# RWKV head sets of two instead of four, with the next set's preparation emitted between the chain steps of the current set

## The chip, the cores and the metric

One Trainium2 chip, all 8 NeuronCores. The metric is device time in microseconds of the slowest core, the median over the runs of a kernel. Lower is better.

## What is computed

One layer of a streaming encoder: layer norm, a token mixer with two head groups on the same input (windowed attention and RWKV-7), an output projection, layer norm, a convolutional feed-forward part, layer norm. D_MODEL is 2048, four prompt sequences of 2048 frames and eight sampled ones of 32 frames. The change lies in the RWKV-7 group, 16 heads of 64:

```python
def step(S, inp):
    r_t, w_t, k_t, v_t, a_t, b_t = inp
    sa = jnp.einsum('bhij,bhj->bhi', S, a_t)
    S = S * w_t[:, :, None, :] + sa[..., None] * b_t[:, :, None, :] + v_t[..., None] * k_t[:, :, None, :]
    return S, jnp.einsum('bhij,bhj->bhi', S, r_t)
...
o, wkv_last = wkv7_scan(rh, heads(decay), kh, vh, -kk, kk * ah, wkv0.astype(jnp.float32))
mo = jnp.mean(o, -1, keepdims=True)
vo = jnp.mean(jnp.square(o - mo), -1, keepdims=True)
on = ((o - mo) * lax.rsqrt(vo + LNX_EPS)).reshape(B, T, RW_WIDTH) * lp['lnx_g'] + lp['lnx_b']
bonus = jnp.sum(rh * kh * lp['r_k'].astype(jnp.float32), -1, keepdims=True) * vh
rw_out = ((on + bonus.reshape(B, T, RW_WIDTH)) * g).astype(x.dtype)
```

## The kernel before

Each core walks a sequence of 2048 frames in four groups of 512 (`gi` 0 to 3); group 3 has the core's 32 sampled frames too, as segment `s`. Group 0 only carries RWKV state, group 1 gives outputs for its last quarter, groups 2 and 3 run everything, the feed-forward part included. A group is: input norm and transpose, attention (groups 1 to 3), RWKV, output projection with its norm, feed-forward part (groups 2, 3).

RWKV splits the 512 frames into two segments p0 and p1 of 256 and each of these into 4 chunks of 64. A head pair `hp` (8 of them) fills the 128 partitions. Before, the pairs come in two sets of `HS` = 4 (line 790). For a set the kernel emits, in this order:

- **A** (`stageA`, `prep(.., "A")`): the pair's input projections (`rw_inproj`: a weight tile of 128 columns, 16 matmuls of 128x512, then copies and the token shift on ACT and DVE), and some 15 short elementwise steps that hand over between ACT, DVE and POOL, with a few matmuls.
- **B** (`prepB`): small 64x64 matmuls and their copies out of PSUM, a five-level inversion. B of a pair is emitted in lockstep with A of the next pair, so a set of four is A, three times A beside B, and B.
- **the chain** (line 1010 on): p0, p1 (and s) one after the other, chunk after chunk, all pairs of the set in one instruction group. A chunk has four matmul groups: X, copied to `Xb` by ACT; U, copied to `Ub` by DVE; S, added into the state `S32` by DVE and copied to `Sb` by ACT for the next chunk; O, the output, copied to `Osb` by ACT, needed by nobody in the chain. X, U and S hang on each other.
- **the post** (`post`, from line 1090): for each pair and segment with outputs a mean (matmul, ACT copy), square, second mean, Ln and Exp on ACT, a subtraction on POOL, two DVE steps, one ACT step, and a product on POOL into `mixT`. In the kernel before, all pairs and segments of a set go in lockstep, each with buffers of its own (`ptm`).

The order on each engine is the order of emission: every engine has one list of instructions and runs it in that order, with semaphore waits in between. `rr` takes a step of each of its generators in turn, a step being what is emitted up to a `yield`. Tiles live in scopes; a tile that is allocated after a scope has closed waits at its first write for the last use of everything in closed scopes (`grave`).

Weight tiles of the projections go through three slots (`wsl`) by `Prefetch`, whose DMAs are on POOL's list: the DMA of tile i+2 is emitted when tile i is asked for, so it stands on POOL behind all that was emitted for POOL before it. `op` records every instruction at line 202 and `dma` every transfer at line 144, so the profile has these lines for nearly all instructions, and tiles tell them apart.

Of the kernel before, what the change touches and what calls it, by code (L numbers as in the profile page):

```python
# [226 lines left out]
def build(debug=None, ngroups=NG, stop=None):  # L227
# [254 lines left out]
    for gi in range(ngroups):  # L482
# [5 lines left out]
        with scope():  # L488
# [244 lines left out]
            with scope():  # L733
                lor = {sg.name: sb("lor_" + sg.name, [128, 3, sg.T], BF16) for sg in rsegs}
                raws = [{sg.name: sb("raw%d_%s" % (i, sg.name), [128, sg.T + 1]) for sg in rsegs} for i in range(2)]
                t1s = [{sg.name: sb("sht%d_%s" % (i, sg.name), [128, sg.T]) for sg in rsegs} for i in range(2)]
# [38 lines left out]
                lt = {sg.name: sb("lorf_" + sg.name, [128, sg.T]) for sg in rsegs}  # L775
# [12 lines left out]
                HS = 4  # L788
                TMPN = ("xr", "xk", "xv", "sig", "cum", "av", "Pt", "iP", "Pp", "Eh", "tmp", "tmp2", "tmp3", "kkt", "kmod", "bvec")
                for hset in range(8 // HS):  # L790
                    with scope():
                        hps = list(range(hset * HS, (hset + 1) * HS))
                        hsl = slice(hset * HS, (hset + 1) * HS)

                        def per(nm, shape_fn, dt=BF16):
                            return [{sg.name: sb("%s%d_%s" % (nm, i, sg.name), shape_fn(sg), dt) for sg in rsegs} for i in range(HS)]
                        AR = per("AR", lambda sg: [128, sg.nch, 2, 64])
                        W4 = per("W4", lambda sg: [128, sg.nch, 2, 64])
                        K4 = per("K4", lambda sg: [128, sg.nch, 2, 64])
                        Tt = per("Tt", lambda sg: [128, sg.nch, 64])  # L800
                        VT = per("VT", lambda sg: [128, sg.nch, 3, 64])
                        gv = per("gv", lambda sg: [128, sg.T])
                        bon = per("bon", lambda sg: [128, sg.T])
                        PC = {sg.name: sb("PC_" + sg.name, [128, sg.nch, HS]) for sg in rsegs}
                        Osb = {sg.name: sb("Osb_" + sg.name, [128, HS, sg.T]) for sg in rsegs}
                        with scope():
                            tm = {sg.name: {nm: sb("%s_%s" % (nm, sg.name), [128, sg.T]) for nm in TMPN} for sg in rsegs}
                            xb2 = [tm, tm]
                            BK2 = [{sg.name: sb("BK%d_%s" % (i, sg.name), [128, sg.nch, 2, 64], BF16) for sg in rsegs} for i in range(2)]
                            HAT2 = [{sg.name: sb("HAT%d_%s" % (i, sg.name), [128, sg.nch, 3, 64], BF16) for sg in rsegs} for i in range(2)]  # L810
                            Lc2 = [[{sg.name: sb("Lc%d%d_%s" % (j, i, sg.name), [128, sg.nch, 64], BF16) for sg in rsegs} for i in range(2)] for j in range(2)]
                            Wc2 = [[{sg.name: sb("Wc%d%d_%s" % (j, i, sg.name), [128, sg.nch, 64], BF16) for sg in rsegs} for i in range(2)] for j in range(2)]

                            def prep(hi, hp, sg, part):
                                T_, C, nch = sg.T, sg.C, sg.nch
                                n_ = sg.name
                                t = tm[n_]
                                BK, HAT, Lc, Wc = BK2[hi % 2], HAT2[hi % 2], Lc2[hi % 2], Wc2[hi % 2]
                                xs_ = xb2[hi % 2][n_]
                                xr, xk, xv, sig, cum, av = xs_["xr"], xs_["xk"], xs_["xv"], t["sig"], t["cum"], t["av"]  # L820
                                Pt, iP, Pp, Eh, tmp, tmp2, tmp3 = t["Pt"], t["iP"], t["Pp"], t["Eh"], t["tmp"], t["tmp2"], t["tmp3"]
                                kkt, kmod, bvec = t["kkt"], t["kmod"], t["bvec"]
                                lr = lor[n_]
                                ARh, W4h, K4h, Tth, VTh, BKs, HATs = AR[hi][n_], W4[hi][n_], K4[hi][n_], Tt[hi][n_], VT[hi][n_], BK[n_], HAT[n_]
                                hc = slice(hp * 128, (hp + 1) * 128)
                                if part == "B":
                                    yield from prepB(hi, hp, sg, ARh, W4h, K4h, Tth, VTh, BKs, HATs, Lc, Wc)
                                    return
                                pw = bank()
                                op("pe", lambda e: e.matmul(pw[:, 0:T_], lwa[0:64, hc], lr[0:64, 0, :], start=True, stop=True, tile_position=(0, 0)), r=[lwa, lr], w=[pw])  # L830
                                op("act", lambda e: e.activation(sig[:], pw[:, 0:T_], AF.Sigmoid, bias=vec[:, V_W0 + hp:V_W0 + hp + 1]), r=[pw, vec], w=[sig])
                                yield
                                pa = bank()
                                op("pe", lambda e: e.matmul(pa[:, 0:T_], lwa[64:128, hc], lr[64:128, 0, :], start=True, stop=True, tile_position=(64, 0)), r=[lwa, lr], w=[pa])
                                op("act", lambda e: e.activation(av[:], pa[:, 0:T_], AF.Sigmoid, bias=vec[:, V_A0 + hp:V_A0 + hp + 1]), r=[pa, vec], w=[av])
                                yield
                                if sg.out:
                                    pg = bank()

                                    def mmg(e):  # L840
                                        e.matmul(pg[:, 0:T_], lg[:, hc], lr[:, 1, :], start=True, stop=False)
                                        return e.matmul(pg[:, 0:T_], lgb[0:32, hc], lr[0:32, 2, :], start=False, stop=True)
                                    op("pe", mmg, r=[lg, lgb, lr], w=[pg])
                                    op("act", lambda e: e.copy(gv[hi][n_][:], pg[:, 0:T_]), r=[pg], w=[gv[hi][n_]])
                                yield
                                op("dve", lambda e: e.tensor_tensor_scan(cum[:], rmask[:, 0:T_], sig[:], 0.0, ALU.mult, ALU.add), r=[sig, cst], w=[cum])
                                yield
                                op("act", lambda e: e.activation(Pt[:], cum[:], AF.Exp, scale=-C0), r=[cum], w=[Pt])
                                op("act", lambda e: e.activation(iP[:], cum[:], AF.Exp, scale=C0), r=[cum], w=[iP])
                                op("pool", lambda e: e.tensor_tensor(tmp[:], cum[:], sig[:], ALU.subtract), r=[cum, sig], w=[tmp])  # L850
                                yield
                                op("act", lambda e: e.activation(Pp[:], tmp[:], AF.Exp, scale=-C0), r=[tmp], w=[Pp])
                                cum3 = v3(cum[:], C)
                                op("dve", lambda e: e.tensor_tensor(v3(tmp2[:], C), cum3, cum3[:, :, C - 1:C].to_broadcast([128, nch, C]), ALU.subtract), r=[cum], w=[tmp2])
                                yield
                                op("act", lambda e: e.activation(Eh[:], tmp2[:], AF.Exp, scale=C0), r=[tmp2], w=[Eh])
                                op("act", lambda e: e.activation(PC[n_][:, :, hi:hi + 1], cum3[:, :, C - 1:C], AF.Exp, scale=-C0), r=[cum], w=[PC[n_]])
                                op("act", lambda e: e.activation(tmp3[:], xk[:], AF.Square, scale=vec[:, V_KK + hp:V_KK + hp + 1]), r=[xk, vec], w=[tmp3])
                                yield
                                pn = bank()  # L860
                                op("pe", lambda e: e.matmul(pn[:, 0:T_], bones, tmp3[:], start=True, stop=True), r=[cst, tmp3], w=[pn])
                                op("act", lambda e: e.activation(tmp3[:], pn[:, 0:T_], AF.Ln, bias=1e-18, scale=1.0), r=[pn], w=[tmp3])
                                yield
                                op("act", lambda e: e.activation(tmp3[:], tmp3[:], AF.Exp, scale=-0.5), r=[tmp3], w=[tmp3])
# [119 lines left out]
                            def inproj3(hi, hp):  # L984
                                xx = xb2[hi % 2]
                                if need_r:
                                    rw_inproj(3 + hp * 3 + 0, {n_: xx[n_]["xr"] for n_ in xx})
# [520 lines left out]
```

How the kernel before makes its waits and increments, by code:

```python
    def _needs(self, eng, reads, writes):  # L90
        need = {}
        wd = self.waited[eng]
        def add(kc):
            k, c = kc
            if k[0] == "E" and k[1] == "pe" and eng == "pe":
                return
            if wd.get(k, 0) >= c:
                return
            if need.get(k, 0) < c:
                need[k] = c
        for b in reads:
            if b.w is not None:
                add(b.w)
        for b in writes:
            if b.w is not None:
                add(b.w)
            for k, c in b.r.items():
                add((k, c))
        st = self.streams[eng]
        for k, c in need.items():
            wd[k] = c
            sem = self.sems[k]
            st.append(lambda e, sem=sem, c=c: e.wait_ge(sem, c))
# [9 lines left out]
    def op(self, eng, fn, reads=(), writes=()):  # L124
# [3 lines left out]
        c = self.count[key]  # L128
        sem = self.sems[key]
        rec = _Rec()
        fn(rec)
        calls = rec.calls
        self.streams[eng].append(lambda e, calls=calls, sem=sem: _replay(e, calls).then_inc(sem, 1))
        self.ninst[eng] += 1
        self._mark(key, c, reads, writes)
# [14 lines left out]
    def finish(self):  # L150
        fin = {}
        for k, c in self.final:
            fin[k] = max(fin.get(k, 0), c)
        for k, c in fin.items():
            sem = self.sems[k]
            self.streams["sp"].append(lambda e, sem=sem, c=c: e.wait_ge(sem, c))
        streams = self.streams
        with self.nc.Block() as block:
            @block.tensor
```

## Time and profile before

| | us |
|---|---|
| median of the runs (2) | 4397.82 |
| the two runs | 4347.3 and 4448.34 |
| the profiled execution, its own time | 4304.47 |
| its span, slowest core (6) | 4302.4 |
| spans of the eight cores | 4271.2 to 4302.4 |
| granted TensorE clock, mean per core | 0.727 to 0.731 |

All rows below are of core 6. Names with `pb` are PSUM banks. A window's row gives its edges and its length, then busy time and instruction count of each engine, then the granted TensorE clock as a share of full speed (1.00 is 2.4 GHz, 0.50 is 1.2 GHz), the DMA share and GB/s. "PE" is matmuls, "PEld" weight loads.

### The profile page before, as it was taken

The numbers are of one execution on the slowest core, as the hardware profiler recorded it, in microseconds if no ns is written. First come the engines' busy times: TensorE is split into PE (matmuls) and PEld (weight loads), VectorE is DVE, ScalarE is ACT, GpSimd is POOL, SyncE is SP. The second block draws the span as 40 slices with busy tenths as digits, with TensorE's granted clock in tenths as the row PEclk, the third lists the DMA queues.
The fourth block names the chain that finished last, engine by engine and source line by source line (L and its number), as shares of the span: only waits on it lengthen the run. The fifth ranks groups of instructions, "written<-read, shape, count | busy, mean of one in ns | idle before, by whom it ended". The sixth has DMA issues, their size and how long they took to land.

```text
span 4302.4 us, 78623 instructions; the slowest of 8 cores (4271.2 to 4302.4 us)
## 1 busy us (share of the span) xinstructions
PE 2740.5 (64%) x26744; PEld 1535.4 (36%) x26744; DVE 1947.2 (45%) x4728; ACT 1606.4 (37%) x3990; POOL 623.7 (14%) x980
## 2 busy tenths in 40 slices
PE   1656266564267657465999914776576708888893
PEld 0334124343142434332544403245345304333341
DVE  3434334342344444323566654444344124566656
ACT  2646236462213545412323221256454124322321
POOL 0323013130001322200101000032221100000000
PEclk9656576675566667577999957576665859998896
DMA  3200242113222102137778723031020334655651
GB/s 73 49 15 18 58 80 38 23 29 60 73 52 40 31 16 36 19 61 134 122 139 141 134 78 69 2 54 18 16 35 7 79 69 84 116 88 93 117 104 43
DMA packets 59175, 270.34 MB, mean 63 GB/s; under 512 B 10144, under 2 KB 13120, under 8 KB 48864
## 3 DMA queue, kind: packets, MB, share of 16 engines
q0 software_dynamic: 47136, 232.35, 31.0%
q1 hardware_dynamic: 11648, 32.98, 2.2%
q8 instruction: 221, 3.62, 0.3%
q14 instruction: 170, 1.39, 0.1%
HBM read 487.98 MB, written 9.65 MB: 116 GB/s over the span
## 4 chain that ended last, share of the span: by engine, by line
PE 41%; ACT 18%; DVE 16%; issue 13%; DMA 7%; POOL 3%; DVEq 1%; ACTq 1%; SPq 0%; POOLq 0%
PE pb L202 41%; DVE acc_u L202 4%; ACT acc_u L202 3%; DMA wos_u<-w_out 2%; ACT hT_u L202 2%; DVE R_u L202 2%; DVE hT_u L202 2%; DMA wsl_u<-w_up 2%; DMA wab_u<-w_att 2%; DVE Ub_u L202 1%; ACT xnb_u L202 1%; ACT L202 1%; DVE st_l_u L202 1%; DMA wsl_u<-w_rw 1%; DVE st_in_u L202 1%
## 5 line engine op out<-in xcount | busy, mean ns | idle before, releaser
L202 PE MATMUL pb<-hT_u,wsl_u 128*128 128x512 bf16 (+1 forms) x6256 | 1084.2, 331 | 99.7 <-DMA wsl_u<-w_rw 38.8
L202 PEld LDWEIGHTS pb<-hT_u,wsl_u 128*128 128x128 bf16 x6256 | 486.8, 100 | 651.9 <-issue 196.7
L202 PE MATMUL pb<-wds_u,actT_u 128*128 128x512 bf16 (+1 forms) x1584 | 405.3, 411 | 85.6 <-ACT Ub_u L202 77.3
L202 DVE SCALAR_TENSOR_TENSOR acc_u<-Ub_u,cvw_u,acc_u 128x512 f32<-128x512 f32 (+1 forms) x528 | 308.7, 585 | 192.4 <-ACT acc_u L202 164.3
L202 PE MATMUL pb<-cb_u,xnb_u 128*128 128x128 bf16 (+1 forms) x432 | 47.8, 300 | 425.3 <-ACT xnb_u L202 425.3
L202 ACT COPY Ub_u<-pb 128x512 f32<-128x512 f32 (+1 forms) x264 | 116.4, 441 | 455.6 <-PE pb L202 374.0
L202 PEld LDWEIGHTS pb<-wds_u,actT_u 128*128 128x128 bf16 (+1 forms) x1584 | 154.6, 102 | 314.5 <-issue 174.4
L202 DVE TENSOR_TENSOR R_u<-pb,R_u 128x512 f32<-128x512 f32 (+1 forms) x360 | 248.5, 690 | 37.2 <-DVE R_u L202 1.4
L144 POOL DMA_DIRECT2D wsl_u<-w_up x176 | 92.9, 529 | 1054.5 <-PE pb L202 1048.9
L202 ACT ACTIVATE acc_u<-Ub_u,cvb_u,cvw_u 128x512 f32<-128x512 f32 (+1 forms) x264 | 179.5, 680 | 168.8 <-DVE Ub_u L202 167.4
L202 PE MATMUL pb<-Tt_p_u,Lc_p_u 64*64 64x64 bf16 x2560 | 128.7, 236 | 165.2 <-ACT Lc_p_u L202 109.9
L202 DVE TENSOR_TENSOR Tt_p_u<-pb,Tt_p_u 128x256 bf16<-128x256 f32 x320 | 129.3, 421 | 218.0 <-PE pb L202 208.0
L202 PE MATMUL pb<-wos_u,mixT_u 128*128 128x512 bf16 (+1 forms) x640 | 157.3, 403 | 102.9 <-DMA wos_u<-w_out 102.9
L202 PEld LDWEIGHTS pb<-cb_u,xnb_u 128*128 128x128 bf16 (+1 forms) x432 | 41.8, 141 | 431.4 <-issue 431.4
L202 PE MATMUL pb<-tmp_p_u,cst_u 128*128 128x256 f32 x208 | 107.8, 670 | 129.3 <-ACT tmp_p_u L202 77.2
L202 DVE TENSOR_SCALAR hT_u<-pb,vec_u 128x128 bf16<-128x128 f32 (+1 forms) x216 | 87.0, 403 | 222.9 <-ACT hT_u L202 204.2
L202 PEld LDWEIGHTS pb<-Tt_p_u,Lc_p_u 64*64 64x64 bf16 x2560 | 98.6, 141 | 193.3 <-issue 190.6
L202 PE MATMUL pb<-wab_u,hT_u 128*128 128x256 bf16 (+1 forms) x816 | 114.1, 309 | 53.7 <-DMA wab_u<-w_att 51.3
L202 ACT ACT_TABLE_LOAD x77 | 98.8, 1283 | 130.5 <-DVE mv_l_u L202 82.9
L202 DVE COPY raw_p_u<-carry_p_u 128x1 f32<-128x1 f32 x200 | 30.0, 150 | 258.1 <-ACT raw_p_u L202 257.7
L144 POOL DMA_DIRECT2D wsl_u<-w_rw x100 | 55.0, 552 | 629.9 <-PE pb L202 626.4
L202 PE MATMUL pb<-Lc_p_u,Wc_p_u 64*64 64x64 bf16 x2560 | 125.0, 235 | 30.5 <-ACT Wc_p_u L202 22.2
(291 smaller groups left out, 4950.4 us busy)
## 6 DMA issues: line engine op xcount, KB each, us to landing
wsl_u<-w_up POOLq DMA_DIRECT2D x176, 512.0 KB, 6.3
wsl_u<-w_rw POOLq DMA_DIRECT2D x100, 512.0 KB, 5.7
wds_u<-w_dn POOLq DMA_DIRECT2D x22, 2048.0 KB, 15.6
wos_u<-w_out POOLq DMA_DIRECT2D x12, 2048.0 KB, 15.9
xt_u<-xseq SPq DMA_DIRECT2D x16, 1024.0 KB, 5.0
wab_u<-w_att POOLq DMA_DIRECT2D x15, 1024.0 KB, 9.9
y_main<-R_u SPq DMA_DIRECT2D x8, 1024.0 KB, 3.9
g2bc_u<-ln2g SPq DMA_DIRECT2D x2, 1024.0 KB, 11.6
```

Of the source, the lines that this page charges most:

```text
L144: self.streams[eng].append(lambda e, o=out_ap, i=in_ap, sem=sem: e.dma_start(out=o, in_=i).then_inc(sem, 16))
L202: r = getattr(e, name)(*a, **k)
```

## The change

`HS` becomes 2, so a group has four sets (`NSET`). The tiles that a set hands to its chain are allocated twice (`SLOT`) and used in turn, outside of any scope inside RWKV; the chain's `Sb`, `Xb`, `Ub` are per slot too. To make room, `raws` and `t1s` have one buffer in place of two, `lt` shares the buffer of `t1s`, `tmp3` shares that of `tmp2`, and `ptm` is one set of tiles for all pairs. A set's preparation (`stageAB`) and its chain with post (`chainpost`) are generators now. The first set's preparation is emitted alone. Then, for set k, the loop emits three steps of the preparation of set k+1 and one step of the chain of set k, until the preparation has ended, and then what is left of chain and post of set k. The last set's chain and post are emitted alone. The chain yields after X, U and S, and the post goes pair after pair.

```diff
-                raws = [{sg.name: sb("raw%d_%s" % (i, sg.name), [128, sg.T + 1]) for sg in rsegs} for i in range(2)]
-                t1s = [{sg.name: sb("sht%d_%s" % (i, sg.name), [128, sg.T]) for sg in rsegs} for i in range(2)]
+                raws = [{sg.name: sb("raw%d_%s" % (i, sg.name), [128, sg.T + 1]) for sg in rsegs} for i in range(1)] * 2
+                t1s = [{sg.name: sb("sht%d_%s" % (i, sg.name), [128, sg.T]) for sg in rsegs} for i in range(1)] * 2
...
-                lt = {sg.name: sb("lorf_" + sg.name, [128, sg.T]) for sg in rsegs}
+                lt = t1s[0]
...
-                HS = 4
-                TMPN = ("xr", "xk", "xv", "sig", "cum", "av", "Pt", "iP", "Pp", "Eh", "tmp", "tmp2", "tmp3", "kkt", "kmod", "bvec")
-                for hset in range(8 // HS):
-                    with scope():
+                HS = 2
+                NSET = 8 // HS
+                CHAIN_EVERY = 3
...
+                SLOT = [alloc_set(0), alloc_set(1)]
...
+                ptm1 = {sg.name: {nm: sb("%s_%s" % (nm, sg.name), [128, sg.T]) for nm in ("osq", "msb", "tq")} for sg in rsegs}
+
+                def rr_gen(gens):
+                    gens = list(gens)
+                    while gens:
+                        for g_ in list(gens):
+                            try:
+                                next(g_)
+                            except StopIteration:
+                                gens.remove(g_)
+                        yield
+
+                def make_set(hset):
+                    D_ = SLOT[hset % 2]
...
+                    ptm = [ptm1 for _ in range(HS)]
...
+                        Pt, iP, Pp, Eh, tmp, tmp2, tmp3 = t["Pt"], t["iP"], t["Pp"], t["Eh"], t["tmp"], t["tmp2"], t["tmp2"]
...
-                            rr([stageA(0, hps[0])])
-                            for hi, hp in enumerate(hps):
-                                gl = [prep(hi, hp, sg, "B") for sg in rsegs]
-                                if hi + 1 < HS:
-                                    gl = [stageA(hi + 1, hps[hi + 1])] + gl
-                                rr(gl)
+                    def stageAB():
+                        yield from rr_gen([stageA(0, hps[0])])
+                        for hi, hp in enumerate(hps):
+                            gl = [prep(hi, hp, sg, "B") for sg in rsegs]
+                            if hi + 1 < HS:
+                                gl = [stageA(hi + 1, hps[hi + 1])] + gl
+                            yield from rr_gen(gl)
+
+                    def chainpost():
...
                                 op("dve", lambda e: e.tensor_tensor(S32[:, hsl, :], S32[:, hsl, :], PC[n_][:, c, :].unsqueeze(2).to_broadcast([128, HS, 64]), ALU.mult),
                                    r=[S32, PC[n_]], w=[S32])
+                                yield
                                 pU = bank()
...
                                 op("dve", lambda e: e.tensor_copy(Ub[:].rearrange("p h i -> p (h i)"), pU[:, 0:HS * 64]), r=[pU], w=[Ub])
+                                yield
                                 pS = bank()
...
                                     op("act", lambda e: e.copy(Sn[:], S32[:, hsl, :]), r=[S32], w=[Sn])
+                                yield
                                 pO = bank()
...
-                            rr([post(hi, hp, sg) for hi, hp in enumerate(hps) for sg in rsegs if sg.out])
+                        for hi, hp in enumerate(hps):
+                            yield from rr_gen([post(hi, hp, sg) for sg in rsegs if sg.out])
...
+                sets_ = [make_set(k_) for k_ in range(NSET)]
+                rr([sets_[0][0]()])
+                for k_ in range(NSET):
+                    cp_ = sets_[k_][1]()
+                    if k_ + 1 < NSET:
+                        ab_ = sets_[k_ + 1][0]()
+                        cnt_ = 0
+                        cp_done = ab_done = False
+                        while not (cp_done and ab_done):
+                            if not ab_done:
+                                try:
+                                    next(ab_)
+                                except StopIteration:
+                                    ab_done = True
+                            cnt_ += 1
+                            if not cp_done and (ab_done or cnt_ % CHAIN_EVERY == 0):
+                                try:
+                                    next(cp_)
+                                except StopIteration:
+                                    cp_done = True
+                    else:
+                        rr([cp_])
```

## Rows read from the trace of the kernel before

**Rows 1.** The page: busy time and share of each engine over the span.

```profile
PE 2740.5 (64%) x26744; PEld 1535.4 (36%) x26744; DVE 1947.2 (45%) x4728; ACT 1606.4 (37%) x3990; POOL 623.7 (14%) x980
```

**Rows 2.** Windows (columns first): a set in preparation, and its middle, by group.

```profile
core 6: us, PE busy (x) PEld busy (x) DVE busy (x) ACT busy (x) POOL busy (x), PEclk, DMA share, GB/s
285.10:425.70 140.60, 89.34 (x1443) 57.48 (x1440) 59.05 (x153) 89.31 (x248) 44.99 (x61) 0.66 0.12 21
325.30:390.00 64.70, 43.34 (x720) 28.08 (x720) 28.54 (x77) 44.56 (x126) 22.17 (x30) 0.68 0.11 20
...
818.90:983.80 164.90, 103.22 (x1489) 63.49 (x1488) 72.31 (x190) 96.22 (x265) 50.33 (x71) 0.69 0.19 33
870.20:947.40 77.20, 54.94 (x762) 33.16 (x764) 35.84 (x97) 48.51 (x135) 24.53 (x34) 0.70 0.17 29
...
1582.20:1756.90 174.70, 110.25 (x1504) 67.58 (x1504) 78.91 (x206) 97.30 (x270) 53.80 (x75) 0.66 0.18 32
1633.30:1718.90 85.60, 60.12 (x773) 35.44 (x770) 39.36 (x106) 49.04 (x136) 26.22 (x36) 0.66 0.15 26
...
3077.30:3278.80 201.50, 133.87 (x1832) 88.34 (x1832) 92.83 (x306) 115.90 (x393) 61.33 (x106) 0.63 0.16 28
3135.20:3233.80 98.60, 70.85 (x948) 46.15 (x948) 45.61 (x155) 58.32 (x200) 30.32 (x52) 0.66 0.14 23
```

**Rows 3.** Windows: chain (groups 0, 2, 3) and post (groups 1 to 3).

```profile
425.70:460.30 34.60, 13.58 (x320) 11.05 (x320) 10.20 (x24) 6.27 (x17) 0.00 (x0) 0.50 0.01 2
...
1018.40:1033.70 15.30, 7.50 (x16) 5.02 (x16) 7.22 (x16) 7.58 (x20) 5.78 (x8) 0.61 0.00 0
...
1756.90:1791.50 34.60, 18.90 (x513) 16.44 (x514) 10.21 (x24) 8.22 (x25) 0.00 (x0) 0.50 0.01 2
1791.50:1814.80 23.30, 8.99 (x32) 6.93 (x32) 13.74 (x32) 14.85 (x41) 12.46 (x16) 0.72 0.00 1
...
3278.80:3319.50 40.70, 22.84 (x557) 18.96 (x558) 11.45 (x27) 9.22 (x27) 0.00 (x0) 0.50 0.04 9
3319.50:3349.90 30.40, 14.22 (x69) 12.02 (x68) 16.27 (x49) 17.71 (x61) 14.56 (x24) 0.67 0.05 10
```

**Rows 4.** Chain of work that ended last, one chunk (start us, us, what).

```profile
1762.73 0.38 ACT Xb_u L202
...
1763.25 0.44 PE pb L202 x8
...
1763.78 0.44 DVE Ub_u L202
...
1764.35 0.65 PE pb L202 x16
```

**Rows 5.** Groups by form: ACT and DVE at 512 columns.

```profile
L202 ACT COPY Z_u<-pb 128x512 f32<-128x512 f32 x18 | 10.6, 586 | 216.1 <-PE pb L202 216.1
...
L202 DVE TENSOR_TENSOR R_u<-pb,R_u 128x512 f32<-128x512 f32 x320 | 221.3, 692 | 33.1 <-DVE R_u L202 1.4 <-PE pb L202 0.7
```

**Rows 6.** Windows: A alone, A beside B, B alone, all in group 2.

```profile
1596.40:1617.50 21.10, 8.64 (x27) 4.26 (x28) 7.82 (x12) 10.92 (x30) 12.63 (x17) 0.60 0.00 0
1673.40:1699.10 25.70, 15.29 (x298) 11.24 (x292) 14.20 (x32) 16.64 (x50) 12.59 (x17) 0.54 0.01 1
1741.70:1756.90 15.20, 11.77 (x320) 10.55 (x320) 8.28 (x22) 9.16 (x32) 0.00 (x0) 0.50 0.02 4
```

**Rows 7.** Groups by form in the post of group 1, second set.

```profile
L202 PE MATMUL pb<-Osb_p_u,bones_u 128*128 128x256 f32 x8 | 3.8, 651 | 0.7 <-ACT Osb_p_u L202 0.7
...
L202 POOL TENSOR_TENSOR mixT_u<-osq_p_u,gv_p_u 128x256 bf16<-128x256 f32 x4 | 2.9, 720 | 3.1 <-DVE osq_p_u L202 2.6
```

**Rows 8.** Chain of work that ended last, between two sets of group 2.

```profile
1581.55 0.49 POOL mixT_u L202
...
1582.15 5.15 DMA wsl_u<-w_rw
...
1587.54 4.92 PE pb L202 x16
```

More of the change, by code:

```diff
@@ new lines, in build, with alloc_set, per @@
+                HS = 2
+                NSET = 8 // HS
+                CHAIN_EVERY = 3
+                TMPN = ("xr", "xk", "xv", "sig", "cum", "av", "Pt", "iP", "Pp", "Eh", "tmp", "tmp2", "kkt", "kmod", "bvec")
+                def alloc_set(par):
+                    def per(nm, shape_fn, dt=BF16):
+                        return [{sg.name: sb("%s%d%d_%s" % (nm, par, i, sg.name), shape_fn(sg), dt) for sg in rsegs} for i in range(HS)]
+                    d = {}
+                    d["AR"] = per("AR", lambda sg: [128, sg.nch, 2, 64])
+                    d["W4"] = per("W4", lambda sg: [128, sg.nch, 2, 64])
+                    d["K4"] = per("K4", lambda sg: [128, sg.nch, 2, 64])
+                    d["Tt"] = per("Tt", lambda sg: [128, sg.nch, 64])
+                    d["VT"] = per("VT", lambda sg: [128, sg.nch, 3, 64])
+                    d["gv"] = per("gv", lambda sg: [128, sg.T])
+                    d["bon"] = per("bon", lambda sg: [128, sg.T])
+                    d["PC"] = {sg.name: sb("PC%d_%s" % (par, sg.name), [128, sg.nch, HS]) for sg in rsegs}
+                    d["Osb"] = {sg.name: sb("Osb%d_%s" % (par, sg.name), [128, HS, sg.T]) for sg in rsegs}
+                    d["Sb"] = [sb("Sb0_%d" % par, [128, HS, 64], BF16), sb("Sb1_%d" % par, [128, HS, 64], BF16)]
+                    d["Xb"] = sb("Xb%d" % par, [128, HS, 64], BF16)
+                    d["Ub"] = sb("Ub%d" % par, [128, HS, 64], BF16)
+                    return d
@@ new lines, in build @@
+                SLOT = [alloc_set(0), alloc_set(1)]
+                tm = {sg.name: {nm: sb("%s_%s" % (nm, sg.name), [128, sg.T]) for nm in TMPN} for sg in rsegs}
+                xb2 = [tm, tm]
+                BK2 = [{sg.name: sb("BK%d_%s" % (i, sg.name), [128, sg.nch, 2, 64], BF16) for sg in rsegs} for i in range(2)]
+                HAT2 = [{sg.name: sb("HAT%d_%s" % (i, sg.name), [128, sg.nch, 3, 64], BF16) for sg in rsegs} for i in range(2)]
+                Lc2 = [[{sg.name: sb("Lc%d%d_%s" % (j, i, sg.name), [128, sg.nch, 64], BF16) for sg in rsegs} for i in range(2)] for j in range(2)]
@@ new lines, in build @@
+                Wc2 = [[{sg.name: sb("Wc%d%d_%s" % (j, i, sg.name), [128, sg.nch, 64], BF16) for sg in rsegs} for i in range(2)] for j in range(2)]
+                ptm1 = {sg.name: {nm: sb("%s_%s" % (nm, sg.name), [128, sg.T]) for nm in ("osq", "msb", "tq")} for sg in rsegs}
[8 more added lines that the diff above has]
+                        yield
@@ new lines, in chainpost, with post @@
+                        for hi, hp in enumerate(hps):
+                            yield from rr_gen([post(hi, hp, sg) for sg in rsegs if sg.out])
+                    def post(hi, hp, sg):
+                        T_, n_ = sg.T, sg.name
+                        osq, msb, tq = ptm[hi][n_]["osq"], ptm[hi][n_]["msb"], ptm[hi][n_]["tq"]
+                        O_ = Osb[n_]
+                        cs = slice(sg.off, sg.off + T_)
+                        pm = bank()
+                        op("pe", lambda e: e.matmul(pm[:, 0:T_], bones64[:], O_[:, hi, :], start=True, stop=True), r=[bones64, O_], w=[pm])
+                        op("act", lambda e: e.copy(msb[:], pm[:, 0:T_]), r=[pm], w=[msb])
+                        yield
+                        op("act", lambda e: e.activation(osq[:], O_[:, hi, :], AF.Square), r=[O_], w=[osq])
+                        op("dve", lambda e: e.tensor_tensor(tq[:], msb[:], msb[:], ALU.mult), r=[msb], w=[tq])
+                        yield
+                        pq = bank()
+                        op("pe", lambda e: e.matmul(pq[:, 0:T_], bones64[:], osq[:], start=True, stop=True), r=[bones64, osq], w=[pq])
+                        op("dve", lambda e: e.tensor_tensor(tq[:], pq[:, 0:T_], tq[:], ALU.subtract), r=[pq, tq], w=[tq])
+                        yield
+                        op("act", lambda e: e.activation(tq[:], tq[:], AF.Ln, bias=LNX_EPS, scale=1.0), r=[tq], w=[tq])
+                        op("pool", lambda e: e.tensor_tensor(osq[:], O_[:, hi, :], msb[:], ALU.subtract), r=[O_, msb], w=[osq])
+                        yield
+                        op("act", lambda e: e.activation(tq[:], tq[:], AF.Exp, scale=-0.5), r=[tq], w=[tq])
+                        op("dve", lambda e: e.tensor_tensor(osq[:], osq[:], tq[:], ALU.mult), r=[osq, tq], w=[osq])
+                        yield
+                        op("act", lambda e: e.activation(osq[:], osq[:], AF.Identity, scale=vec[:, V_XG + hp:V_XG + hp + 1], bias=vec[:, V_XB + hp:V_XB + hp + 1]),
+                           r=[osq, vec], w=[osq])
+                        op("dve", lambda e: e.tensor_tensor(osq[:], osq[:], bon[hi][n_][:], ALU.add), r=[osq, bon[hi][n_]], w=[osq])
+                        yield
+                        op("pool", lambda e: e.tensor_tensor(mixT[:, 8 + hp, cs], osq[:], gv[hi][n_][:], ALU.mult), r=[osq, gv[hi][n_]], w=[mixT])
+                        yield
```

415 lines of the change are left out of this document (183 added, 232 removed).

## The prediction

> **What bounds the kernel now.** I first read the page. Matmuls are busy for 64% of the span, DVE for 45%, ACT for 37% [rows 1]; nothing is saturated, so the order of the work and its waits set the time, and the slices show that each stage has its own limit. Next I laid the timeline of groups 0 to 3 beside the code. The edges of the stretches below are the start of the first inversion tile (`Tt`) of each head pair, the start of `Sb` of the first chunk, and the end of the last `mixT` product. The windows between these edges show the reader four things.
>
> First, a set's preparation: 140.6, 164.9, 174.7 and 201.5 us in groups 0 to 3 [rows 2]. In its middle, where A of a pair runs beside B of the pair before, ACT is busy 49.0 of 85.6 us and PE 60.1 in group 2; handovers in lockstep fill the rest. Second, the chain: 34.6 us for eight chunks, with DVE busy 10.2 us and ACT 8.2, that is, pure latency, and the granted clock is 0.50 (1.2 GHz) all through [rows 3]. Third, the post: 15.3 us for four units (pair times segment) in group 1, 23.3 for eight in group 2, 30.4 in group 3 with the four small `s` units [rows 3]. Fourth, POOL's list between two sets: the weight DMA starts behind the last `mixT` product at 1582.15, takes 5.15 us, and its 16 matmuls follow at 1587.54 [rows 8]. So chain plus post are exposed twice per group, and they are what the change wants to cover: in group 2 twice 57.9 = 116 us.
>
> All changed work is in RWKV; the output projection and the feed-forward part keep theirs.
>
> **What the emission order really covers.** I counted steps. The preparation of a set of two gives 54: 18 for A of the first pair, 18 for A beside B, 18 for B alone. One chain step comes after every third, so 18 steps. A chunk has three, so 6 of 8 chunks are placed inside a preparation; 2 chunks and the whole post follow it. This holds for three of four sets. The fourth set's chain and post are alone. No post lies beside a preparation in the order of the lists.
>
> **Term 1, preparation.** Before, a set is A, A beside B three times, B. After, the same four pairs take A, A beside B, B twice. The stretch "total minus middle" of rows 2 is just one such short set: the middle holds two of the three overlapped periods, those that are followed by another projection. Its price is 140.6-64.7 = 75.9, 164.9-77.2 = 87.7, 174.7-85.6 = 89.1, 201.5-98.6 = 102.9 us. Two of them in place of one long set: 151.8-140.6 = 11.2, then 10.5, 3.5 and 4.3 us, sum 29.5. There are two long sets per group: **+59 us** [rows 2]. The end points of this term are 0 (if an A without a B neighbour is that much quicker than I read) and twice the value.
>
> **Term 2, chain.** A chunk took 34.6/8 = 4.3 us with four pairs [rows 3]. With two, each instruction is half as wide but as many follow each other. PE: 16 matmuls took 0.65 us and 8 took 0.44 [rows 4], so X and S save 0.21 each, and U, from 8 to 4, half of that. ACT: 0.373 at 256 columns (the 0.38 of rows 4) against 0.586 at 512 [rows 5], so 0.107 for going to 128, twice on the path. DVE: 0.425 (the 0.44 of rows 4) against 0.692, so 0.133, twice. Together 0.53+0.21+0.27 = 1.0: **3.3 us a chunk**, 32 chunks in place of 16. Alone, eight chunks are 26.4 us.
>
> What does a chunk cost when it is placed in a preparation? The trace has no such case. Nearest is B beside A: A alone takes 21.1 us, B alone 15.2, both together 25.7 [rows 6]; B's 15.2 us cost 4.6 there, 30% of their length. The lower bound is 0; the upper is the full 3.3, since every list runs in order: an ACT copy of X stands in front of the next elementwise step of A and waits for its matmuls, and so do all behind it, on which DVE and POOL wait in turn. I take 40%, a bit over B's share, because a chain step waits on three engines in turn and a third of the steps fall into B alone, where PE and ACT are the path. Per overlapped set 6 x 3.3 x 0.4 = 7.9 us, then 2 x 3.3 = 6.6 us in the open. Per group 3 x (7.9+6.6) + 26.4 = 69.9, against 2 x 34.6 = 69.2 before: +0.7 in each of groups 0 to 2. In group 3 the `s` chunk took 40.7-34.6 = 6.1 us; at 3.3/4.3 it is 4.7, four times in the open: 69.9+18.8 = 88.7 against 81.4, +7.3. Sum **+9 us**: doubling the number of chunks eats what is hidden.
>
> **Term 3, post.** Of four units in 15.3 us, each costs PE twice 3.8/4 = 0.94 us (both means) and POOL 0.72 in the tail [rows 7], 2.6 in all. So two units take 15.3-5.2 = 10.1, and one takes 7.5. The second pair shares `ptm1` and can only take its means (2 x 0.94 and a copy of 0.37, 2.3 us; for one unit 1.3) under the tail of the first. Two pairs: 17.9 us in group 2, 13.7 in group 1; in group 3 an `s` unit adds (30.4-23.3)/4 = 1.8, so 21.5. Four sets against two: 54.8-30.6 = 24, 71.6-46.6 = 25, 86.0-60.8 = 25. **+74 us**. This stays in the open, because the next A needs its third weight tile, and the DMA of it is behind the last product on POOL, as now [rows 8]. If the first stage of the second pair were not covered it would be 9 sets x 2 us more; if the two pairs overlapped fully it would be 9 x 7 less (11 and 10 us a set).
>
> **Edits at nothing.** Single `raws` and `t1s`: a tile's copies and shift are some 3 us on ACT and DVE, under the 4.92 us of the next tile's matmuls [rows 8]; with that cover gone the excess per tile would be their handover, below 1 us on 100 tiles. `lt` on `t1`, `tmp3` on `tmp2`: the sharer comes later on the same engine anyway. Closed scopes gone: the wait of `xr` on the last `mixT` product goes, but the DMA wait on the same product is later and stays.
>
> **Sum.** 59+9+74 = +142 us on the profiled execution's 4304.5, so 4446.5, +3.3%. Its span is 2 us below its own time and 93 below the median of the runs, 4397.8. I put the same difference on the median: **4540 us**.
>
> A rule of the skill speaks for the change. The Trainium skill, "Perfetto Trace Analysis", section Optimization Strategy, says that interleaving regimes with different most-contended engines may help. Rows 3 and 6 agree in part: the chain has idle engines, and B beside A shows such a gain. By that rule the 12 x 7.9 us of hidden chain would fall to near 0 and the sum to +47. Against it stands the same skill, "TensorE: Matmul & The Clock Gate", Architectural detail: it calls ACT and DVE strict FIFO. By that alone the sum would go towards the upper bound. I go by rows 6.
>
> **The rivals.**
> *Chain for nothing.* All overlapped chunks vanish in idle time: 142-95 = +47 us, 4445. For it: ACT is busy only 10.9 of 21.1 us in A alone [rows 6]. Against: those gaps are handovers that queued chain steps lengthen. A variant has the same size: the clock, 0.50 in the chain and 0.66 in the preparation [rows 2, 3], rises because matmuls lie closer. PE is busy 89, 103, 110 and 134 us in a preparation of groups 0 to 3 [rows 2], 873 us over two sets each; if half of it is on the path, a fifth more clock gives 437 x (1-1/1.2) = 73 us, +69 us in all.
> *Chain at full price.* Each placed chunk costs 3.3: 12 x 6 x 3.3 x 0.6 = +143 more, so +285, 4683. For it: in-order lists. Against: B's 30%.
> *Posts go under the next A (faster).* The mechanism: POOL's DMA wait is not what holds the next A; its projections and elementwise steps run on while the post's handovers leave gaps. Price: nine of twelve posts vanish, 3 x (13.7+17.9+21.5) = 159 us, and with the chain for nothing 142-159-95 = -112, 4286. It decides from the point where over 47 us of post are hidden on top of a free chain. For it: two projection tiles already start before a post ends. Against: rows 8.
> *The change doesn't do what it says* is half built into the forecast: no post and a quarter of the chain are not overlapped.
>
> **How the numbers follow.** Forecast 57% (own range +90 to +210), chain for nothing or clock 20%, full price 15%, faster 8%. A measurement here tells about 2% (88 us) from no change. Slower by more: 0.57 x 0.93 + 0.15 = 0.68. Within: 0.20 and the rest of the forecast = 0.24. Faster by more: 0.08. The range leaves out about half of the faster case and the top of the full price: 4380 to 4660; its low end also has room for terms 1 and 3 at their lower ends.
>
> **What would show it.** Right: chunk spacing in an open chain near 3.3 us; of eight `Xb` copies of a set six lie before the next set's first `mixT`, and two follow closely; two post bursts per set with 7 to 8 us between their ends in group 2; the first weight DMA of the next set right behind the last `mixT`. Preparations with chain steps about 8 us longer than the first one of a group. RWKV of group 2 about 500 us where it was about 465. Wrong: preparations lengthened by under 2 us or over 15; projections of the next set starting well before the last product; a clock clearly over 0.66 in RWKV; or a difference outside RWKV.

## The result, and the profile after

The changed kernel takes 4432.77 us (median of 11 runs) against 4305.78 us for the kernel before (median of 10 runs on the same chip). The ratio is 1.0217, with a 95% interval of 1.0165 to 1.0268: slower, by 2.2%. The interval lies clear of no change, but not clear of 2%. In some executions the cores of one die show a lower granted clock and the time is some per cent longer; the ratios leave these out on both sides and the medians do not, so the text goes by ratios, and rows and sums of instruction times come from cores without it. The median of 4397.82 us shown ahead of the prediction stood on two runs 101 us apart (4347.3 and 4448.34); the lowest of the ten is 4304.55.

The page of the changed kernel: busy time and share of each engine, and the shares of the chain that ended last. It answers [rows 1].

```profile
PE 2837.1 (64%) x26559; PEld 1575.9 (36%) x26744; DVE 1987.9 (45%) x4926; ACT 1647.0 (37%) x4164; POOL 623.7 (14%) x980
...
PE 41%; ACT 17%; DVE 17%; issue 13%; DMA 8%; POOL 2%; DVEq 1%; ACTq 1%; SPq 0%; POOLq 0%
```

Nothing is fuller than before. DVE has 198 more instructions and ACT 174 more, for 41 us more of busy time each: twice as many chain steps at half the width. The profiled execution took 4420.8 us. The span and the granted clock of its cores:

```profile
core 0: 4384.0 us, clock 0.722
core 1: 4358.6 us, clock 0.722
core 2: 4365.3 us, clock 0.720
core 3: 4385.2 us, clock 0.720
core 4: 4419.0 us, clock 0.701
core 5: 4396.9 us, clock 0.704
core 6: 4406.9 us, clock 0.712
core 7: 4385.2 us, clock 0.711
```

The rows of this kernel come from core 2. Windows of core 2 (columns as in [rows 2]): four preparations with chain steps placed in them (groups 0 to 3), what is open behind the third of these (two chunks, then the post), the last chain of group 2 and its post, and the last posts of groups 1 and 3.

```profile
357.60:438.20 80.60, 47.89 (x838) 31.87 (x837) 35.13 (x94) 47.99 (x136) 21.90 (x29) 0.65 0.04 8
923.10:1012.60 89.50, 55.09 (x893) 35.36 (x892) 41.11 (x114) 52.45 (x148) 24.86 (x34) 0.68 0.14 25
1590.80:1686.20 95.40, 59.96 (x943) 39.42 (x941) 45.10 (x122) 54.03 (x154) 27.36 (x39) 0.65 0.19 35
3094.40:3202.40 108.00, 70.79 (x1103) 49.29 (x1103) 52.13 (x170) 63.16 (x215) 32.08 (x55) 0.64 0.17 31
1686.20:1692.60 6.40, 3.25 (x65) 2.69 (x66) 1.75 (x6) 1.53 (x7) 0.00 (x0) 0.50 0.00 0
1692.60:1709.30 16.70, 12.31 (x31) 6.63 (x32) 7.39 (x16) 7.93 (x21) 5.94 (x9) 0.54 0.01 1
1824.40:1850.40 26.00, 12.09 (x257) 9.62 (x258) 7.99 (x26) 5.69 (x25) 1.49 (x2) 0.50 0.01 2
1850.40:1867.30 16.90, 7.64 (x16) 4.58 (x16) 7.39 (x16) 8.04 (x21) 5.87 (x8) 0.50 0.00 0
1056.60:1071.10 14.50, 4.43 (x8) 2.18 (x8) 3.31 (x8) 4.49 (x11) 2.78 (x4) 0.50 0.00 1
3396.90:3415.70 18.80, 9.67 (x33) 7.58 (x33) 8.84 (x25) 9.58 (x31) 6.87 (x12) 0.59 0.08 17
```

Windows of the same core that count only the instructions on `Xb`, for the third of these preparations and the open stretch right behind it (columns: PE, PEld and ACT busy, then clock and DMA).

```profile
1590.80:1686.20 95.40, 1.93 (x24) 1.35 (x24) 1.62 (x6) 0.65 0.19 35
1686.20:1692.60 6.40, 0.63 (x8) 0.42 (x8) 0.53 (x2) 0.50 0.00 0
```

Six copies of X on ACT (x6) lie in the preparation and two behind it, as counted from the emission order. Eight chunks alone take 26.0 us, 3.25 each. The granted clock is 0.50, that is 1.2 GHz, in an open chain as before [rows 3], and 0.64 to 0.68 in the preparations, where it was 0.63 to 0.69 [rows 2]: placing matmuls of the chain there did not raise it. In the posts it is lower than before, 0.50 to 0.59 where it was 0.61 to 0.72 [rows 3]; what that cost was not worked out.

The chain of work that ended last, one open chunk of core 2 (start us, us, what), which answers [rows 4]:

```profile
1838.61 0.27 ACT Xb_u L202
...
1839.02 0.33 PE pb L202 x4
...
1839.45 0.30 DVE Ub_u L202
...
1839.89 0.44 PE pb L202 x8
...
1840.42 0.30 DVE S_p_u L202
...
1840.80 0.31 ACT Sb_u L202
```

Each step that [rows 4] shows is shorter now, none is halved. Between two sets of group 2, in place of [rows 8]:

```profile
1708.62 0.49 POOL mixT_u L202
...
1709.22 5.25 DMA wsl_u<-w_rw
1714.48 0.25 issue
1714.72 4.02 PE pb L202 x20
```

Where the time went shows best in the RWKV stretch of each group, from its first `sig` to the issue of the first weight of the output projection (in group 0 to the next group's input tile). Means of cores 0 to 3, in us, worked out from the instruction times of the two traces; "rest" is the span without these four stretches:

| | g0 | g1 | g2 | g3 | sum | rest |
|---|---|---|---|---|---|---|
| before | 335.2 | 413.1 | 454.3 | 528.4 | 1731.0 | 2556.1 |
| after | 349.9 | 445.1 | 472.0 | 547.7 | 1814.7 | 2558.5 |
| difference | +14.7 | +32.0 | +17.7 | +19.3 | **+83.7** | +2.4 |

The whole difference lies in RWKV. The forecast had +142 there.

The same stretches can be cut into parts without a gap, which gives the terms of the forecast one by one. A set's preparation ends with the last copy of ACT into `VT`, its chain with the last addition into the state, its post with the last `mixT` product; what lies inside a preparation is counted as preparation. Sums over the four groups, means of cores 0 to 3, us. Two experiments of the next section stand beside: the changed kernel without overlap, and the kernel before with sets of two.

| | preparation | chain in the open | post | rest | sum |
|---|---|---|---|---|---|
| before | 1305.0 | 284.6 | 139.8 | 1.7 | 1731.0 |
| before with sets of two | 1352.0 | 428.8 | 168.2 | 1.5 | 1950.5 |
| changed, without overlap | 1353.0 | 421.4 | 199.1 | 1.5 | 1974.9 |
| changed | 1424.0 | 190.1 | 199.1 | 1.5 | 1814.7 |

### The profile page after: what moved, and what is told of

Read it like the earlier page. It is cut to its first block, busy times and chain, and to the rows that moved or that the text cites. A ratio compares the mean times of both kernels' runs of the same rounds, so it can differ in the third digit from the quotient of the medians.

```text
span 4419.0 us, 79530 instructions; the slowest of 8 cores (4358.6 to 4419.0 us)
## 1 busy us (share of the span) xinstructions
PE 2837.1 (64%) x26559; PEld 1575.9 (36%) x26744; DVE 1987.9 (45%) x4926; ACT 1647.0 (37%) x4164; POOL 623.7 (14%) x980
## 4 chain that ended last, share of the span: by engine, by line
PE 41%; ACT 17%; DVE 17%; issue 13%; DMA 8%; POOL 2%; DVEq 1%; ACTq 1%; SPq 0%; POOLq 0%
PE pb L202 41%; DVE acc_u L202 4%; ACT acc_u L202 3%; DMA wsl_u<-w_up 2%; DMA wos_u<-w_out 2%; DVE R_u L202 2%; ACT hT_u L202 2%; DVE hT_u L202 2%; ACT xnb_u L202 1%; DVE st_l_u L202 1%; DVE Ub_u L202 1%; DVE st_in_u L202 1%; DMA wab_u<-w_att 1%; ACT L202 1%; ACT tmp_p_u L202 1%
## 5 line engine op out<-in xcount | busy, mean ns | idle before, releaser
L202 PE MATMUL pb<-hT_u,wsl_u 128*128 128x512 bf16 (+1 forms) x6124 | 1121.8, 342 | 77.1 <-DMA wsl_u<-w_up 35.4
L202 PEld LDWEIGHTS pb<-hT_u,wsl_u 128*128 128x128 bf16 x6256 | 502.8, 102 | 660.5 <-issue 373.8
L202 PE MATMUL pb<-wds_u,actT_u 128*128 128x512 bf16 (+1 forms) x1548 | 416.6, 427 | 50.9 <-ACT Ub_u L202 38.2
L202 DVE TENSOR_TENSOR Tt_p_u<-pb,Tt_p_u 128x256 bf16<-128x256 f32 x320 | 130.2, 421 | 168.2 <-PE pb L202 156.9
L202 PE MATMUL pb<-Sb_u,AR_p_u 64*64 64x64 bf16 x512 | 47.0, 238 | 145.4 <-ACT Sb_u L202 125.4
```

Source lines behind the costliest of these rows:

```text
L202: r = getattr(e, name)(*a, **k)
```

## The experiments

For the stretches of the experiments the sum of the four groups is given in the same manner, against 1731.0 before and 1814.7 after, from one profiled execution each: of cores 0 to 3, or of cores 4 to 7 where the text says so. The cores of one execution differ by 2 to 9 us in this sum, so differences of a few us carry nothing.

**What is hidden: no overlap.** The changed kernel, with chain and post behind each preparation.

```diff
-                CHAIN_EVERY = 3
+                CHAIN_EVERY = 1000
```

> The changed kernel, but no chain step is emitted between preparation steps (every 1000th step in place of every 3rd), so the 18 chain steps of three sets per group stand in the open. My theory (a placed chunk costs about 2 us less than its 3.3 in the open; six chunks in 12 sets): the changed kernel plus 12 x 6 x 2.2 = about +160 us, and the preparation stretches of group 2 shrink from 95 to about 89 us. Rival 'chain at full price': no difference to the changed kernel. Rival 'chain for nothing': +240 us.

Measured: ratio 1.0585 (1.0477 to 1.0693); sum 1974.9, which is +160 against after, as expected, and +244 against before. Windows of group 2 (core 4): two preparations without chain steps, a chain, a post.

```profile
1700.60:1788.90 88.30, 53.94 (x752) 33.84 (x750) 40.05 (x104) 50.32 (x137) 27.35 (x38) 0.64 0.20 37
1831.30:1919.10 87.80, 52.22 (x750) 33.09 (x748) 40.31 (x104) 49.63 (x136) 26.27 (x37) 0.68 0.14 25
1919.10:1945.30 26.20, 12.11 (x257) 9.60 (x258) 7.00 (x24) 5.57 (x24) 0.00 (x0) 0.50 0.01 2
1945.30:1962.10 16.80, 8.07 (x28) 4.91 (x28) 8.21 (x18) 8.51 (x23) 5.89 (x8) 0.60 0.01 1
```

So the overlap does its work: it hides 160 us. 72 chunks are placed (6 in each of 12 sets), so each saves 160/72 = 2.2 of its 3.2 us and costs 1.0, or 31%. The table of parts agrees: 231 us of chain leave the open and the preparations grow by 71, which is 31%. Single pairs of preparations scatter around that: in group 2 it is 95.4 us with six chunks and 88 without, 1.2 a chunk or 38%. Without overlap, then, the other half of the change (sets of two pairs, with their posts one after the other) costs +244 us.

**The half sets alone.** The kernel before with short sets and nothing else.

```diff
-                HS = 4
+                HS = 2
```

> The kernel before with sets of two in place of four and nothing else (scopes, double buffers, posts of a set in lockstep). Terms 1 and 2 without any hiding: preparation +59, chain 32 chunks of 3.3 against 16 of 4.3: 4 x (4 x 26.4 - 69.2) + 8 = +154, posts of two pairs in lockstep against four: 10.1 to 15.3 each, about +35: some +250 us on the kernel before. If sets of two cost little by themselves (rival: the loss comes from the interleaving), the difference is under 100 us.

Measured: ratio 1.0533 (1.0352 to 1.0713); sum 1950.5, +219.5. Windows of group 2 (core 4): preparation, chain, post.

```profile
1576.00:1667.00 91.00, 53.25 (x737) 33.17 (x736) 39.67 (x102) 48.59 (x134) 27.32 (x38) 0.62 0.20 36
1667.00:1692.90 25.90, 11.95 (x256) 9.46 (x256) 6.81 (x24) 5.61 (x23) 0.00 (x0) 0.50 0.01 2
1692.90:1706.20 13.30, 12.38 (x53) 7.08 (x48) 7.62 (x19) 8.86 (x24) 5.71 (x9) 0.88 0.01 2
```

The expectation was 30 us high. The ratio is uncertain by 1.8 points either way, but it is clear of 1, and short sets by themselves cost about 220 us in the profiled execution. Here the two pairs of a post go together and take 13.3 us, where one after the other they take 16.8. That is the difference to the +244 of the run above: in the table of parts the posts are 31 us dearer one after the other (199.1 against 168.2), the chain in the open is 7 us cheaper, and the preparations are equal to 1 us.

**The edits priced at nothing.** The kernel before with one buffer each for `raws` and `t1s`, `lt` on `t1s`, and `tmp3` on `tmp2`.

```diff
-  raws = [... for i in range(2)]
-  t1s = [... for i in range(2)]
+  raws = [... for i in range(1)] * 2
+  t1s = [... for i in range(1)] * 2
-  lt = {sg.name: sb("lorf_" + sg.name, ...)}
+  lt = t1s[0]
```

> The kernel before with only the memory savings of the change: one raws and one t1s buffer, lt on t1s, tmp3 on tmp2. My theory: 0 us (within 5), all hidden under the projections' matmuls. Rival: the handover per weight tile shows, 100 tiles x 0.5 to 1 us = +50 to +100 us.

Measured: ratio 1.0018 (0.9984 to 1.0052); sum 1737.7, +6.7. The ratio shows no difference. The sum is a little over the 5 us that were allowed and far below the +50 to +100 of the rival.

**More overlap: a chain step after every preparation step.**

```diff
-                CHAIN_EVERY = 3
+                CHAIN_EVERY = 1
```

> The changed kernel with a chain step after every preparation step in place of every third: all 40 steps of chain and post lie inside the 54 of the preparation. My theory (post and last two chunks are in the open because of the emission order alone): they cost the preparation some 40% of their 24 us in its place, in 12-3 sets with posts and 3 without: about -110 us against the changed kernel, so near the kernel before or 1% faster. Rival 'it is the serial post, wherever it stands, and POOL's list': post products on POOL stand in front of the preparation's POOL steps, so the preparation grows by the full 17 us: no gain.

Measured: the lowest of 6 runs is 4350.8 us, 38 below the lowest of the changed kernel (4388.83); there is no ratio for it. The sum on cores 4 to 7 is 1776.6, also 38 less; −110 was expected. Windows of core 4, from the end of one preparation to the end of the next, chain and post included:

```profile
1582.50:1695.30 112.80, 76.71 (x1042) 47.76 (x1041) 52.56 (x144) 62.27 (x180) 32.95 (x46) 0.65 0.18 30
1695.30:1808.10 112.80, 75.67 (x1039) 47.33 (x1037) 52.54 (x144) 62.19 (x182) 31.10 (x43) 0.67 0.09 16
```

A whole set takes 112.8 us, where after has 95.4+6.4+16.7 = 118.5. The 23.1 us of the last two chunks and the post, once placed, still cost 17.4, which is 75%. Against the empty preparation, the 43.0 us of chain and post cost 24.8, or 58%. Over all four groups the further placing did still less: by instruction times some 237 us of chain and post left the open, and 38 were saved, so 84% stayed; group 0 even became 4 us longer. The expectation took 40%, near the price of the sparse chunks, for everything and was three times too high: the share depends on what is placed and how densely.

**What holds the next A: the weights issued early.** In `rw_inproj`, the queue of weight loads is filled right after the matmuls instead of at the next tile's turn, so no issue stands behind a post on POOL.

```diff
                                 pbs[sg.name] = (pb, sg.off - sg0.off)
+                    rwq._fill()
```

> The changed kernel, with the DMA of weight tile i+2 emitted as soon as the matmuls of tile i-1 are, that is at the end of a pair's projections, ahead of that pair's POOL steps and of the post's products, not at the next pair's first projection. My theory (POOL's list holds the next preparation back: 5 us of DMA behind the last product at nine boundaries with a post, and again some 4 us at a pair whose third tile is late): nine times 5 and some 16 times 3 to 4, about -100 us against the changed kernel. Rival 'the post's handovers hold the preparation, not the DMA': under -20 us.

Measured: ratio 1.0176 (1.0089 to 1.0263), which overlaps that of the changed kernel; sum 1793.7, −21, where −100 was expected. That is near the rival, which had under 20. The expectation counted nine boundaries between a post and a preparation; the emission order has six, two in each of groups 1 to 3, because the third set's post is followed by the last chain. The chain of work that ended last at the same boundary (core 2):

```profile
1587.39 0.89 POOL mixT_u L202
...
1588.36 0.42 ACT osq_p_u L202
...
1589.03 13.02 PE pb L202 x52
```

The DMA is gone from the chain, and PE is in its place: 13.0 us of means and projections. In the changed kernel PE had done two projection tiles by then, partly under the end of the post, and waited for the third. From the end of the post to the next `sig` it is 9.9 us in place of 13.1 here; over the six boundaries the gain is 1 to 3 us each and 13 in sum. So the wait named in the forecast was real, but only the smaller part of its 5 us was to be had: behind it stood the post's own handovers and PE's list.

**The same line in the kernel before.** Only `rwq._fill()` is added, at the same place.

> The kernel before with the same early weight DMA and nothing else. Theory: three boundaries with a post (one in each of groups 1 to 3) give 12 us each, the time from the second tile's last matmul (1575.7) to the third's first (1587.5), and the second pair of eight sets 3 to 4 us each: about -60 us. Rival: none, under -10 us.

Measured: ratio 0.9913 (0.9877 to 0.9949); sum 1694.9, −36, where −60 was expected. The projections of the next set and the boundary of group 2 (core 2; the first line is of the timeline, the others of the chain that ended last):

```profile
1542.46 10.52 PE L202 MATMUL pb<-hT_u,wsl_u 128*128 128x512 bf16 x48
...
1555.35 0.68 POOL mixT_u L202
...
1556.53 0.16 DVE raw_p_u L202
```

The next `raw` starts 1.2 us after the start of the last product; from the end of that product to `sig` it is 7.6 us in place of 16.0 on the same core. PE did all three tiles (48 matmuls) under the long post of eight units. The three such boundaries give some 22 of the 36 us; the rest lies mostly inside the preparations of groups 1 to 3 and was not followed further. This one line makes the fastest kernel of the study (lowest run 4269.64 us).

**How far the overlap can be carried.** Four more kernels, each built on the one with early weights. With a step after every second:

> Early weight DMAs on the changed kernel, and a chain step after every second preparation step: 27 steps, so the whole chain and three steps of the post lie in the preparation and 13 of the 16 post steps behind it. Against early weights with every third: chunks placed cost 1.2 and not 3.25 us, so two more in 12 sets give about -45 us. If placing everything is as dear as in the run with a step after each (58% of its length), -20 us.

Measured: ratio 1.0065 (1.0010 to 1.0120), sum 1761 on cores 4 to 7, some 33 us less, between the two prices of the expectation (−45 and −20). Then, instead, the two pairs of a post together again, each with its own `ptm`; room for them came from placing `kkt`, `kmod` and `bvec` on `cum`, `tmp2` and `sig`:

```diff
-                    ptm = [ptm1 for _ in range(HS)]
+                    ptm = ptm2
...
-                        for hi, hp in enumerate(hps):
-                            yield from rr_gen([post(hi, hp, sg) for sg in rsegs if sg.out])
+                        yield from rr_gen([post(hi, hp, sg) for hi, hp in enumerate(hps) for sg in rsegs if sg.out])
```

> Early weight DMAs on the changed kernel, with every third step, and the two pairs of a post in lockstep with tiles of their own, as in the kernel before; room for them from kkt on cum's tile, bvec on sig's and kmod on tmp2's. Against early weights alone, my theory (term 3: two pairs one after the other take 13.9 and 16.5 us, in lockstep some 10 and 13): 4 sets x (3.9 + 3.5 + 3.5), about -40 us, less up to 1 us in each of 32 pairs for kmod's wait on POOL. Rival: the serial post costs nothing because the next preparation's projections run under it: 0 us.

Measured: ratio 1.0056 (1.0019 to 1.0092), sum 1745.3, −48. By parts, the posts are 28 us shorter and the preparations 18, which was not expected and was not followed. Both together:

> Early weight DMAs, posts of a set in lockstep, and a chain step after every second preparation step. Against the same kernel with every third step the whole chain of three sets per group lies inside the preparation: two chunks more in 12 sets, 12 x 2 x (3.25 - 1.2) = -49 us by the price measured for a placed chunk, -36 us if it is what the same step gave with serial posts. That would be some 1% under the kernel before. Rival: placed chunks get dearer the denser they stand, 0 us.

Measured: ratio 0.9962 (0.9936 to 0.9988), sum 1713.1, 32 less than with every third step, where −36 to −49 was expected. This kernel is 0.4% faster than the one before: groups 2 and 3 gain 17 and 9 us, and groups 0 and 1 lose 6 and 2. But it contains the early weights, and the kernel before with that line alone has 0.9913 and 1694.9. Against that one the best form of the rearrangement is 18 us longer (groups 0 to 3: +7, +17, −3, −2), and its lowest run is 16 us longer (4285.36 against 4269.64). So no form tried here shows that the idea of the change itself wins. And with a step after every one:

> The same with a chain step after every preparation step: all 32 steps of chain and post are placed in 54. If a placed post in lockstep costs some 60% of its 10 to 13 us, as the serial one did, another -25 us or so against every second step. Rival: POOL's steps of the post, placed between those of A on POOL's list, delay A so far that it is slower than every second step.

Measured: sum 1762.6, 49 above the one before, where −25 was expected; the lowest of 5 runs is 4341.15 us, against 4285.36. There is no ratio. One set of group 2 with a step after every one, then with every second (core 2):

```profile
1552.10:1665.30 113.20, 74.01 (x1042) 46.45 (x1041) 53.67 (x144) 62.02 (x180) 33.24 (x48) 0.67 0.18 30
1527.10:1633.50 106.40, 72.73 (x1042) 46.85 (x1041) 53.51 (x145) 63.05 (x180) 33.22 (x47) 0.68 0.18 31
```

With the same work in it the set is 7 us longer. It is as long as with serial posts at this density and late weights (112.8), so for a post in the middle of the preparation its own form brought nothing here, and more placing is not better. The rival was right about the direction; that POOL's steps of the post are what delays A was not tested.

## Why the prediction was right and wrong

Slower was right, and so was the place, RWKV. The size was not: +142 us was forecast for the stretches and +84 measured, and the time named, 4540, is 5.4% above the median before.

**The base.** The step "I put the same difference on the median" added 92 us that no mechanism stood behind. The forecast's own ratio, +3.3% on the profiled execution, was 1.1 points too high; the sentence on the median took it to 5.4%. With two runs 100 us apart, the profiled execution's own 4304.5 was the base to take.

**The terms.** The table of parts gives them one by one; the run without overlap separates what the short sets cost from what the overlap hides. They sum to the measured 84 because the table leaves nothing out. The forecast's +9 of term 2 is shown as its two halves, worked out from its own figures.

| | forecast | measured |
|---|---|---|
| term 1, preparation | +59 | +48 |
| term 2, chain: short sets | +152 | +137 |
| term 2, chain: hidden | −143 | −160 |
| term 3, post | +74 | +59 |
| sum | +142 | +84 |

**Term 2, chain: +9 forecast, −23 measured.** This is the largest miss, and it has two halves. The step that failed in the first place is "I take 40%": a placed chunk costs 31% of its length, so 160 us are hidden in place of 143. That 31% is, in this one case, the 30% which [rows 6] showed for B beside A; both reasons for adding to it (three engines in turn, steps in B alone) were argued and moved the sum the wrong way. The other half is the chunk itself, 3.2 to 3.25 us against the 3.3 worked out from step times of [rows 4, 5], and with it the chain in the open, which is 15 us cheaper than forecast.

**Term 3, post: +74 forecast, +59 measured.** Two serial pairs take 14.1, 16.8 and 18.8 us in groups 1 to 3, where 13.7, 17.9 and 21.5 were forecast; the differences to before are 25, 20 and 15 us, where 24, 25 and 25 were forecast. The miss grows with the `s` unit: it was worked out at 1.8 us for each of the two pairs and adds 18.8−16.8 = 2.0 in all.

**Term 1, preparation: +59 forecast, +48 measured.** "Total minus middle" priced the short sets at 75.9, 87.7, 89.1 and 102.9 us. Without overlap they took 75.0, 85.8, 88.9 and 102.5 on average, each 0.2 to 1.9 us less. The method was sound; the term is a small difference of large numbers, and an error of some 0.7 us a set, 16 times, is the 11 us that it was off.

**What was right.** Six of eight chunks placed and two open; 7.0 us between the ends of the two pairs of a post in group 2; preparations 5 to 7 us longer with chain steps, where about 8 was forecast (7.4 in the pair shown); no higher clock in the preparations; nothing outside RWKV; and next to nothing for the edits at nothing. Not right was "RWKV of group 2 about 500 us where it was about 465": that is +35, and it was +17.7.

**"It stays in the open, because the next A needs its third weight tile."** Half right. The weight did start right behind the last product, but with the wait removed only 1 to 3 us of it came back. And where a step after every preparation step does place the post, it costs, with the last two chunks, 75% of its length anyway in group 2.

**The rivals.** *Chain for nothing* fell: taking the overlap away would have cost 240 us, and it cost 160. Its clock variant fell by the clocks above. *Full price* fell: the difference would have been 0. *Posts go under the next A* fell with the boundary shown above. Its price was also too high: by the emission order only six of the twelve posts stand in front of a preparation, not nine, so it came to 106 us and not 159. Nor would an uncovered first stage of the second pair cost "9 sets x 2 us": a post is there in twelve sets. The rule of the Trainium skill ("Perfetto Trace Analysis", section Optimization Strategy), that interleaving regimes with different most-contended engines may help, holds here in direction: with one chain step in three, two thirds of what is placed disappears. It did not pay, because the room for it was made by halving the sets, which cost 244 us, and overlap took back 160. Overlap with sets of four was not tried.

Two things are open: why a chunk placed sparsely costs 31% and denser work 58% to 84%, for which no engine or wait was singled out, and why posts in lockstep shorten the preparations as well.

## What to carry to other kernels

Price the loss of width before the gain of overlap: a chunk of this dependent chain took three quarters of its time at half the width, and there were twice as many, so cutting a batch in two to make room for pipelining started with a debt, here 244 us (220 with the posts still in lockstep), of which the overlap repaid 160. For the share that a placed chain still costs, start from the nearest measured pair that runs together and count in the emission order what is really placed; here that share held for one step in three and not for more. Take the base of a forecast from a profiled execution or from more than two runs. Before rearranging compute, look whether a load's issue stands in an engine's list behind work that it doesn't need; moving it there was one line and gave 0.9%, more than the best form of the whole rearrangement, which included it (0.4%). And compare a rearrangement with the kernel before plus every line that would help that one too.

## What the runs showed of the hardware

At 1.2 GHz four, eight and sixteen small matmuls took 0.33, 0.44 and 0.65 us as a group. These three lie on a line of 0.22 us and 0.027 for each matmul, so two thirds of a group of four does not depend on their number. Steps on ACT took 0.27 at 128 columns, 0.38 at 256 [rows 4] and 0.586 at 512 [rows 5], and on DVE 0.30, 0.44 and 0.692; these are copies, but for the last of DVE, which is an addition. A chunk of half the width is thus three quarters as long (3.25 against 4.3 us).

The same latency-bound work costs very different shares when it is placed beside other work: 31% with one chain step in three, 58% for chain and post with one in one. PE, the busiest engine, was busy for 68% of that last window (76.7 of 112.8 us) and for 63% of the preparation with one step in three (60.0 of 95.4), so busy time doesn't foretell the share.

Placing a chain that runs at a granted clock of 0.50 among the matmuls of a preparation left the clock there at 0.64 to 0.68 (0.64 and 0.68 in two preparations without chain steps).
